# Background copies held out of the first gate chunk, gate x on GpSimd's queue, sample sums inverted by Ln and Exp, one bias wait narrowed

## The edit

Five edits. During gate chunk 0 no background copy is issued any more; the same number of places lies in chunks 1 to 14. x of token group 0 of the gates is loaded by GpSimd's queue, from a step before the last tile's rotation. The reciprocal of the sample sums on VectorE becomes Ln and Exp(-1 x) on ScalarE, and `SFIN` comes later among the steps of its index (priority 3.5, behind `QK` at 2). The first tile waits for the bias of k and v only; the sample tile of B2 waits for that of q. SyncE issues that second bias load only when the first has landed.

```diff
         if s == NSAMP - 1 and nm in ("B0", "A"):
-            put(i + 3, 1.5, op="SFIN", t=samp[nm])
+            put(i + 3, 3.5, op="SFIN", t=samp[nm])
...
-    for n, i in ((0, G["A"]["p_end"] + 1), (1, G["A"]["p_end"] + 1), (4, G["A"]["p_end"] + 1), (2, len(pieces)), (3, len(pieces))):
+    put(G["A"]["p_end"], 4.5, op="XG0", t=tiles[-1])
+    for n, i in ((1, G["A"]["p_end"] + 1), (4, G["A"]["p_end"] + 1), (2, len(pieces)), (3, len(pieces))):
         put(i, 9, op="XG", n=n, t=tiles[-1])
... act_attention
+                elif op == "SFIN":
+                    D = sampDA if g["isA"] else sampDB
+                    e.wait_ge(c_fin, 64 if g["isA"] else 48)
+                    e.activation(out=D[:], in_=D[:], func=AF.Ln).then_inc(s_rec, 1)
+                    e.wait_ge(s_rec, 3 if g["isA"] else 1)
+                    e.activation(out=D[:], in_=D[:], func=AF.Exp, scale=-1.0).then_inc(s_rec, 1)
... act_output
-                    if n < 4 and c < 14 and big:
+                    if n < 4 and 1 <= c < 15 and big:
                         bg_copy(e, big.pop(0))
... dve_attention
                         if t["first"]:
-                            e.wait_ge(bias_in[g["gi"]], 32)
+                            e.wait_ge(bias_in[g["gi"]], 32 if g["gi"] else 16)
...
+                        if g["gi"] == 0 and t is samp_tile["B2"]:
+                            e.wait_ge(bias_in[0], 32)
...
-                    e.reciprocal(out=D[:], in_=D[:]).then_inc(s_rec, 1)
-                    e.wait_ge(s_rec, 2 if g["isA"] else 1)
+                    e.wait_ge(s_rec, 4 if g["isA"] else 2)
                     e.tensor_tensor(out=N[:], in0=N[:], in1=D[:], op=ALU.mult).then_inc(s_norm, 1)
... pool_attention
+                elif op == "XG0":
+                    x_own(e, 0)
... sp_bias
             if gi == 0:
+                e.wait_ge(bias_in[0], 16)
                 e.wait_ge(w_in[0][3], 16)
             e.dma_start(out=biasQ[:, q0:q0 + nq], in_=b[0, 0:nq].partition_broadcast(128)).then_inc(bias_in[gi], 16)
```

More of the change, by code:

```diff
@@ L452, in build_program @@
         bg_done = sem("bg_done")
+        s_rec, s_norm = sem("s_rec"), sem("s_norm")
         xg_in, wch_in, ya1_in, ln_in = sems("xg_in", 5), sems("wch_in", 2), sems("ya1_in", 2), sem("ln_in")
@@ L943, in dve_attention @@
                         e.tensor_tensor(out=yb[:, :, CH:], in0=N[:], in1=z[:], op=ALU.mult).then_inc(y_done, 1)
-        s_rec, s_norm = sem("s_rec"), sem("s_norm")
         r_den, r_ln, r_rec, r_num = sem("r_den"), sem("r_ln"), sem("r_rec"), sem("r_num")
```

## The program it belongs to

```python
def _in_proj(x, w_in, b_in):
    parts = jnp.split(x @ w_in + b_in, SPLIT_POINTS, axis=-1)   # q, k, v of A, B0..B2; za, zb, ga, gb
    ...

def _sample_layer(...):
    ...
    kv_a = jnp.concatenate([cache_a, jnp.stack([ka, va], axis=2)], axis=1)
    oa, _ = _gathered_attention(qa, kv_a[:, :, 0], kv_a[:, :, 1], ..., sink_a)   # p / den
    states = [kv_a[:, -ca:]]                                    # the cache, moved on by 8 rows
    for (win, dil), cache, q, k, v in zip(B_PAIRS, caches_b, qb, kb, vb):
        ...
        states.append(kv[:, -cb:])
    ob = _combine_dilations(outs, lses)
    return _out_proj(...), states

def _out_proj(x, oa, ob, za, zb, ga, gb, w_br_a, w_br_b, w_out, ln_g, ln_b):
    ya = oa * jax.nn.silu(za)
    yb = ob * jax.nn.silu(zb)
    m = jax.nn.sigmoid(ga) * (ya @ w_br_a) + jax.nn.sigmoid(gb) * (yb @ w_br_b)
    h = DN_ALPHA * x + m @ w_out
    return LayerNorm(h) * ln_g + ln_b
```

## Baseline

| what | before |
|---|---|
| median of 3 runs (lowest to highest) | 2065.46 us (2063.48 to 2066.8) |
| profiled execution: its time; span of its slowest core (2) | 2063.51 us; 2061.7 us |
| spans of cores 0, 2, 4, 6 | 2057.7, 2061.7, 2060.1, 2059.0 us |
| spans of cores 1, 3, 5, 7 | 2042.4, 2039.9, 2038.7, 2040.2 us |
| TensorE matmul, VectorE, ScalarE, GpSimd busy | 92%, 39%, 29%, 27% |
| DMA engines' busy share, 1095 to 1106 us; 1106 to 1126 us | 0.02; 0.96 |
| the same, 1126 to 1146 us; 1146 to 1166 us | 0.99; 1.01 |

### Its profile

The page is one execution under the profiler, slowest core; times in us unless marked ns, Lnnn a source line. Parts: engine busy times, 40 slices in busy tenths (PEclk is TensorE's granted clock), DMA queues, the critical chain, the costliest instruction groups (busy, mean ns, idle before and its releaser), DMA issues.

```text
span 2061.7 us, 34338 instructions; the slowest of 8 cores (2038.7 to 2061.7 us)
## 1 busy us (share of the span) xinstructions
PE 1897.4 (92%) x12004; PEld 960.2 (47%) x12166; DVE 806.9 (39%) x1362; ACT 607.8 (29%) x825; POOL 551.2 (27%) x1172
## 2 busy tenths in 40 slices
PE   4899999998899889989997789999999999989997
PEld 1344444444555545555554245445444544444443
DVE  0344455553354434554555211111111111119877
ACT  0233332223445535666665211111111111100000
POOL 3455555553334432322222011111111111100000
PEclk9999999999999999999998899999999999999999
DMA  9867799779886657765525976665666552495722
GB/s 151 147 117 136 126 160 170 136 126 181 161 163 124 129 109 175 164 161 145 164 76 138 219 177 151 157 160 122 161 167 140 140 133 45 81 263 207 269 104 82
DMA packets 73735, 305.93 MB, mean 148 GB/s; under 512 B 21728, under 2 KB 32864, under 8 KB 62560
## 3 DMA queue, kind: packets, MB, share of 16 engines
q0 software_dynamic: 29808, 122.48, 37.2%
q10 hardware_dynamic: 3584, 89.27, 16.1%
q1 hardware_dynamic: 40176, 91.99, 13.8%
HBM read 383.82 MB, written 131.60 MB: 250 GB/s over the span
## 4 chain that ended last, share of the span: by engine, by line
PE 73%; DMA 13%; ACT 5%; issue 5%; DVE 2%; POOL 2%; ACTq 0%; SPq 0%; DVEq 0%; POOLq 0%
PE p_acc L559 21%; PE p_ga L691 11%; PE p_gb L696 11%; PE p_o L731 10%; PE p_ma L707 5%; DMA cbk<-ck_b 5%; PE p_acc L581 4%; PE p_mb L712 3%; PE p_ot L637 2%; DMA ya_s<-ytile 2%; PE p_tr L607 2%; DMA xT<-xt 1%; PE p_den L637 1%; DMA m_s<-mo 1%; PE p_st L621 1%
## 5 line engine op out<-in xcount | busy, mean ns | idle before, releaser
L559 PE MATMUL p_acc<-w,xT 128*128 128x512 bf16 (+1 forms) x2708 | 623.5, 374 | 35.3 <-DMA w<-w_b2kv 18.4
L559 PEld LDWEIGHTS p_acc<-w,xT 128*128 128x128 bf16 x2800 | 256.3, 99 | 299.5 <-issue 77.3
L1037 DVE TENSOR_TENSOR tA<-p_ma,sa 128x512 f32<-128x512 f32 (+1 forms) x80 | 49.0, 612 | 551.5 <-PE p_ma L707 527.4
L691 PE MATMUL p_ga<-xg,wch 128*128 128x512 bf16 (+1 forms) x1264 | 244.7, 347 | 0.0
L696 PE MATMUL p_gb<-xg,wch 128*128 128x512 bf16 (+1 forms) x1264 | 244.7, 347 | 0.0
L731 PE MATMUL p_o<-wo,mT 128*128 128x512 bf16 x1066 | 235.7, 381 | 6.7 <-DVE hs L1049 4.7
L902 DVE TENSOR_TENSOR PT<-PT,maskt 128x1024 bf16<-128x1024 bf16 x165 | 124.1, 752 | 252.5 <-ACT PT L811 251.3
L811 ACT ACTIVATE PT<-p_st 128x1024 bf16<-128x1024 f32 x165 | 168.6, 1022 | 170.8 <-PE p_st L621 118.0
L581 PE MATMUL p_acc<-xT,w 128*128 128x256 bf16 x1536 | 190.2, 280 | 0.0
L1171 POOL TENSOR_TENSOR mo<-tA,tB 128x512 bf16<-128x512 f32 x64 | 68.0, 1062 | 419.8 <-DVE tB L1040 419.8
L731 PEld LDWEIGHTS p_o<-wo,mT 128*128 128x128 bf16 x1088 | 106.6, 98 | 135.4 <-issue 8.6
(11 more groups left out here) (118 smaller groups left out, 2031.1 us busy)
## 6 DMA issues: line engine op xcount, KB each, us to landing
sst_b<-cache_b ACTq DMA_DIRECT2D x64, 1020.0 KB, 7.9
xT<-xt POOLq DMA_DIRECT2D x73, 512.0 KB, 8.7
wch<-wch POOLq DMA_DIRECT2D x16, 1408.0 KB, 16.1
hs<-xo SPq DMA_DIRECT2D x17, 1024.0 KB, 7.8
cbk<-ck_b POOLq DMA_DIRECT2D x16, 1024.0 KB, 16.1
y<-hs SPq DMA_DIRECT2D x16, 1024.0 KB, 5.7
sst_b<-cache_b ACTq DMA_DIRECT2D x16, 1008.0 KB, 7.6
xs<-xT SPq DMA_DIRECT2D x17, 512.0 KB, 10.6
```

The lines of the kernel that those rows point to most:

```text
L559: mm = e.matmul(p_acc[st["bank"]][:, 0:st["w"]], lhsT=xT[n % 4][:, k, :], rhs=wslot[st["slot"]][:, k, 0:st["w"]], start=(k == 0), stop=(k ...
L691: mm = e.matmul(pg[s][0][:, 0:nn], lhsT=w[:, k, :], rhs=x[:, :, k, :], start=(k == 0), stop=(k == 15))
```

## On the chip

The kernel needs nearly the same time, 0.47% less.

The kernel after takes 2055.65 us (median of 5 runs, 2053.54 to 2056.85), the kernel before 2065.68 us (median of 4, 2063.48 to 2066.8). The ratio is 0.9953, with a 95% interval of 0.9938 to 0.9967: about 10 us faster, half of what was forecast, and a time at the upper end of the forecast range (2036 to 2056 us). Some runs fall into a slower state, in which a die shows a lower granted clock (one of five of the kernel before, at 2306.35 us), and they are left out of every time here.

The account below looks back on a forecast made before the run. TensorE was taken to bound the kernel at 92% of the span; 6 (division) + 3 (x) + 9 (y_a) + 2 (fewer stops) = 20 us, all in series on TensorE, gave 2045.5 us, range 2036 to 2056 us.

Parts of the forecast that it names:

- The copies: TensorE's wait for the last part of y_a: background copies held back let its store and load land, 9 of 10.3 us.
- The sample division: Masked weights' wait before the gates: mask first on VectorE, reciprocal of sample sums moved to ScalarE, some 6 us go.
- x of the first gates: Wait before the first gates: x leaves GpSimd's queue earlier, chunk 0's weights also start earlier, 3 of 4.4 us.
- The clock: Eight gate matmuls take 3.57 us after a stop, 1.73 in stride; a stop or two fewer returns about 2 us.
- The bias wait: At GpSimd's first rotation and the x load behind it: brings nothing, as both wait for table cs, 14.67 us.
- The feared way: Chunks 0 to 14: ScalarE's passes and shifted copies delay TensorE, near 2071 us; chance 0.03 of slower by over 0.2%.

## Looking back

### Why the prediction was wrong: x was not what the first gate product had to wait for

**The outcome and its main cause.** The kernel became about 10 us faster (ratio 0.9953, interval 0.9938 to 0.9967), and 20 us had been forecast (2045.5 us). The gain has two parts, both on TensorE's way from attention to the gates, on the slower core of each pair. The stretch from the first gate group's product with y_a to the fourth group's fell from 38.4 to 30.4 us because the background copies no longer fill the DMA engines there. The stretch before the first gate product fell from 43.6 to 39.7 us because VectorE's reciprocal no longer stands ahead of a mask. Together with 0.3 us lost between them that is 11.6 us. Of the 8.4 us missing there against the forecast, 5.1 us are missing before the first gate product: TensorE came to the gates earlier and waited longer for chunk 0's weights, 6.8 us on the slowest core.

**The copies: right in mechanism, and nearly in size.** The forecast held the copies to be what kept the last part of y_a from landing and gave 9 us, read from core 2; the wait there was 10.3 us, on the other three slower cores 3.4, 11.4 and 6.9 us, 8.0 us on average. With the copies held in chunk 0 and nothing else changed, no wait for y_a was left on any core and the stretch fell from 38.4 to 30.2 us on the slower cores: 8.2 us. The last 128 KB store of y_a takes 2.3 us to land in the kernel after; before, with copies taking 45.9% of the engines' time and the store's queue 2.3%, it took 33.6 us. The Trainium skill's page DMA: Bandwidth & Descriptors (Queues, rings and completion order) says that a DMA engine goes round its queue rows packet by packet. The trace agrees only so far that two loaded queues had 50.2% and 49.8% of the engines' time while chunk 0's weights and x were both in flight; the turns themselves it does not show.

**The sample division: right in mechanism, but followed one step too short.** The forecast took the 6.56 us of VectorE's reciprocal, which stood ahead of a mask that TensorE waits for, as 6 us won. The 6.4 us stop is indeed gone, and Ln and Exp cost about 1.05 us each on ScalarE. But with this part alone the first gate product came only 4.3 us earlier on the slower cores: behind the stop that vanished stood a wait on a transfer, 4.3 to 4.8 us on the slower cores before and 5.6 to 7.6 us then, whose landing moved less than TensorE did. The issue of chunk 0's weights hangs on the last tile's stores and on GpSimd's own last rotation and casts, and it moved from 25.9 us to 22.0 us, not by 6 (both counted from a weight load of TensorE that has the same place in the order of every kernel).

**x of the first gates: the step that failed.** The forecast said that loading x earlier, while the engines were 2% busy, wins 3 of the 4.4 us for which TensorE waited on it, and took it that chunk 0's weights would be there in time. It wins nothing. Before, x and the weights landed within about a microsecond of each other (43.1 and 42.6 us after that fixed weight load on core 2), so the wait named x only because x came last by half a microsecond; on core 6 the weights came last (42.7 and 43.5 us) and the wait of 4.8 us named them. With x out of the way the wait is 6.8 us and names the weights. With x put back in its old place the first gate product came 0.5 us earlier on the slower cores, not later. With the next x loads (2.5 MB), and the load of y_a behind them, sent only after the weights, it came 4.7 us earlier and the time fell to 0.9914 of before: the weights had been sharing the engines. Of the 9 us forecast for the division and x together, 3.9 us came.

**The clock: not returned.** The forecast added 2 us for a stop or two fewer, since the eight products after a stop run slower. The stop before the gates stayed, and eight products after it still take 3.57 us against 1.73 us in stride, half the rate, as 1.2 GHz is of 2.4 GHz; in the windows from 1126 to 1166 us the granted clock of the kernel after is 0.76 and then 0.66 of full speed (0.76 and 0.73 before). From 1166 to 1194 us, where the wait for y_a is gone, it is 1.00 against 0.89, but the stretch lost no more than the waits for y_a themselves, 8.0 us. The way from the first gate product to the first with y_a took 28.1 us, 27.8 us before, and the way behind the fourth group's product with y_a 857.7 us, 856.9 us before.

**The bias wait: right.** It was to bring nothing, and it moved 3.4 us of waiting for VectorE into 2.7 us more of waiting for GpSimd, which stands behind the table cs in both kernels (14.67 us on one core before, 13.45 us on another after). The kernel after shows 1070.5 us from TensorE's first weight load to the fixed one on the slower cores, 2.8 us more than before; two other kernels with the same bias wait show 1066.9 and 1067.0 us, so this is not its doing. Those 2.8 us, and 0.8 us in the last stretch, are why the spans of the slower cores fell by only 8 us on average (2059.6 to 2051.6) where the stretches lost 11.6 us; what made them is open.

**The feared way.** Copies moved to a later chunk and more work on ScalarE might have cost more than all that is gained, which the forecast held unlikely because the DMA engines were nearly idle there. In the chunk that took the copies they were busy 23% of the time before (core 2, 1725 to 1765 us) and 27% after (core 6, 1715 to 1755 us). The rest of the gates and the output took 857.7 us against 856.9 us, on the faster cores 856.6 against 857.8: nothing that can be told from the spread.

### What to carry to other kernels

In the profile a wait names the transfer that landed last. Look up when the second and third landed too, for a gain is bounded by the next of them, and an earlier arrival of the waiting engine only lengthens the wait. Look it up on more than one core: here cores 2 and 6 named different transfers for the same wait. When a load gates a stage, ask first what it shares the engines with: putting 2.5 MB that are needed later behind it won more here than bringing another load forward. Large background copies beside a small store on the critical path are worth holding back: here that took 8.2 us from one stretch on the slower cores and lengthened no other that can be told from the spread.

### What the runs showed of the hardware that was not expected

- Each pair of cores has a slower and a faster member in every profiled execution, 9 to 22 us apart, and which it is changes; most of the distance lies ahead of the gates (1067.7 against 1057.1 us to the fixed weight load). The Trainium skill's HBM Reference (Specifications (TRN2)) says that the two cores of a domain share its bandwidth. Sharing alone does not say why one of the two is the slower, and no run here had a core's partner idle, so the cause is open.
- A load of 1408 KB of chunk weights by GpSimd's queue took 9.9 to 13.5 us with no other load of its core beside it, 13 to 17 us beside loads of x, and 32.7 us beside copies.
- A store of 128 KB took about 2 us on quiet engines and 4.74 us beside 2 MB of x on another queue.
